# A two-layer trunk kernel: the barrier at a layer's end replaced by counting semaphores, and the result stored by tiles

## What was changed

- The local semaphores are in three groups. GpSimd clears 83 of them ahead of its scatter of gates, 13 in the gather of rows, and 19 at the layer's end; `y_done`, `x_added` and `mix_rstd_ready` are never cleared and count on through the layers.
- The barriers behind the first and the last stage are gone, as is the wait at the loop's end; an engine goes around the loop and waits for `cleared` there.
- VectorE signals every finished tile of X; ScalarE takes that tile's squares at once. Tile 0's factor is made by itself, the other three together. At the kernel's start the table load is moved ahead of the wait for the constants.
- ScalarE starts to split the normed input when the first half of its rows is ready for all tokens.
- SyncE stores the result as four transfers of 512 KB, each behind its tile's signal.

```diff
         @block.sync
             with nc.sync.Fori(0, DEPTH) as l:
+                sp.wait_ge(w_free[0], l * N_PAIRS + 1)
+                sp.sem_inc(layer_entered, 1)
                 for p in range(MIX_GROUPS):
                     q, s = p // 2, p % 2
+                    if p == 1:
+                        sp.wait_ge(x_added, l * NT + NT)
+                        sp.sem_inc(layer_entered, 1)
+                        sp.wait_ge(cleared, l + 1)
+                        sp.sem_inc(layer_entered, 1)
...
-                sp.wait_ge(stage_done, 4 * (S_PEER + 1))
-                layer_end(sp, l)
-            sp.dma_start(out.rearrange("(t p) d -> p t d", p=P), X[:]).then_inc(out_stored, 16)
-            sp.wait_ge(out_stored, 16)
+                sp.sem_inc(layer_left, 1)
+            for t in range(NT):
+                sp.wait_ge(x_added, NT * DEPTH + t + 1)
+                sp.dma_start(out[t * P:(t + 1) * P, :], X[:, t, :]).then_inc(out_stored, 16)
+            sp.wait_ge(out_stored, 16 * NT)
...
         @block.tensor
+            pe.sem_inc(y_done, 2 * NG)
             with nc.tensor.Fori(0, DEPTH) as l:
+                pe.wait_ge(cleared, l + 1)
                 norm_transposes(0, NT)
-                stage_end(pe, l, S_NORM1)
...
-                stage_end(pe, l, S_PEER)
-                layer_end(pe, l)
+                pe.drain().then_inc(layer_left, 1)
...
         @block.scalar
             act.dma_start(cst[:], consts).then_inc(const_loaded, 16)
+            ln_exp_tables()
             act.wait_ge(const_loaded, 16)
             act.dma_start(par[:], params[0]).then_inc(par_loaded, 16)
-            ln_exp_tables()
             for t in range(NT):
                 act.wait_ge(x_loaded[t], 16)
                 squares(t, X[:, t:t + 1], 1)
-            rstd(0, NT)
+                if t == 0:
+                    rstd(0, 1).then_inc(mix_rstd_ready, 1)
+            rstd(1, NT - 1).then_inc(mix_rstd_ready, NT - 1)
             with nc.scalar.Fori(0, DEPTH) as l:
+                act.wait_ge(cleared, l + 1)
-                act.drain().then_inc(rstd_ready, NT)
+                act.sem_inc(rstd_ready, NT)
                 split_w(l, 0, 0, EARLY, cols=16, ring_idle=True)
-                stage_end(act, l, S_NORM1)
...
-                split_source(x_hi, hT)
+                act.wait_ge(mix_first_half, 1)
+                for c in range(DC // 2):
+                    split_x(x_hi, hT, c)
+                act.wait_ge(gained, NT)
+                for c in range(DC // 2, DC):
+                    split_x(x_hi, hT, c)
...
-                stage_end(act, l, S_PEER)
-                squares(0, X, NT)
-                rstd(0, NT)
-                layer_end(act, l)
+                act.drain().then_inc(layer_left, 1)
+                for t in range(NT):
+                    act.wait_ge(x_added, l * NT + (NT + t + 1))
+                    squares(t, X[:, t:t + 1], 1)
+                    if t == 0:
+                        rstd(0, 1).then_inc(mix_rstd_ready, 1)
+                rstd(1, NT - 1).then_inc(mix_rstd_ready, NT - 1)
...
         @block.vector
             with nc.vector.Fori(0, DEPTH) as l:
+                dve.wait_ge(cleared, l + 1)
...
-                norm(0, X, NT, "mix", hT)
-                stage_end(dve, l, S_NORM1)
+                norm(0, X, NT, "mix", hT, ready=lambda t: (mix_rstd_ready, l * NT + (t + 1)), first_half=mix_first_half)
...
+                dve.drain().then_inc(x_added, 1)
+                dve.sem_inc(layer_left, 1)
+                v.tensor_scalar(layer_rows, layer_rows, float(NEXP_HI * P), None, ALU.add)
                 for i in range(2 * NG):
                     t, half = i // 2 + 1, i % 2
-                    dve.wait_ge(y_done, i + 1)
+                    dve.wait_ge(y_done, l * (2 * NG) + (2 * NG + i + 1))
                     xs = X[:, t, half * 512:(half + 1) * 512]
-                    v.tensor_tensor(xs, PS[:, i, :], xs, ALU.add)
-                v.tensor_scalar(layer_rows, layer_rows, float(NEXP_HI * P), None, ALU.add)
-                stage_end(dve, l, S_PEER)
-                layer_end(dve, l)
+                    last = v.tensor_tensor(xs, PS[:, i, :], xs, ALU.add)
+                    if half:
+                        last.then_inc(x_added, 1)
...
         @block.gpsimd
+            pool.sem_inc(cleared, 1)
             with g.Fori(0, DEPTH) as l:
+                pool.wait_ge(y_done, l * (2 * NG) + 2 * NG)
+                pool.sem_inc(layer_entered, 1)
                 g.memset(raw[:, 0:12, 0:CONV_K - 1], 0.0).then_inc(pad_zeroed, 1)
-                lows(0, 0, range(WCHUNKS), cols=16)
-                stage_end(pool, l, S_NORM1)
-                split_w(0, 0, cols=16, first=WCHUNKS)
+                split_w(0, 0, cols=16)
...
                 stage_end(pool, l, S_PQ)
+                for s in until_pick:
+                    pool.sem_clear(s)
...
                 for k in range(N_SLOTS):
                     gather_row(k)
+                    if k == PAIR:
+                        for s in until_peer:
+                            pool.sem_clear(s)
...
-                stage_end(pool, l, S_PEER)
-
                 pool.wait_ge(layer_left, 4 * l + 4)
                 pool.sem_inc(layer_entered, 1)
-                for s in local:
+                for s in until_end:
                     pool.sem_clear(s)
                 pool.sem_inc(cleared, 1)
```

More of the change, by code:

```diff
@@ L319, in trunk_kernel, with lsem @@
         layer_left, cleared, layer_entered = sem("layer_left"), sem("cleared"), sem("layer_entered")
-        local = []
-        def lsem(name):
+        y_done, x_added, mix_rstd_ready = sem("y_done"), sem("x_added"), sem("mix_rstd_ready")
+        until_pick, until_peer, until_end = [], [], []
+        def lsem(name, group=until_pick):
             s = sem(name)
-            local.append(s)
+            group.append(s)
             return s
-        stage_done = lsem("stage_done")
+        stage_done = lsem("stage_done", until_end)
+        mix_first_half = lsem("mix_first_half")
         rstd_ready, hn_ready, transposed, gained = lsem("rstd_ready"), lsem("hn_ready"), lsem("transposed"), lsem("gained")
@@ L352, in trunk_kernel @@
         xg_done, xg_stored = lsem("xg_done"), lsem("xg_stored")
-        sc_done, sc_stored = lsem("sc_done"), lsem("sc_stored")
-        gate_diff, gate_exp, picks_ready = lsem("gate_diff"), lsem("gate_exp"), lsem("picks_ready")
-        zeros_ready, gates_zeroed, scatter_room = lsem("zeros_ready"), lsem("gates_zeroed"), lsem("scatter_room")
+        sc_done, sc_stored = lsem("sc_done"), lsem("sc_stored", until_peer)
+        gate_diff, gate_exp, picks_ready = lsem("gate_diff", until_peer), lsem("gate_exp", until_peer), lsem("picks_ready", until_peer)
+        zeros_ready, gates_zeroed, scatter_room = lsem("zeros_ready"), lsem("gates_zeroed"), lsem("scatter_room", until_peer)
         x_hi_ready, x_lo_ready = lsem("x_hi_ready"), lsem("x_lo_ready")
@@ L359, in trunk_kernel @@
         bc_done = lsem("bc_done")
-        index_ready, macs_done = lsem("index_ready"), lsem("macs_done")
+        index_ready, macs_done = lsem("index_ready", until_end), lsem("macs_done", until_end)
         act_gathered = [sem("act_gathered0"), sem("act_gathered1")]
         row_gathered = [sem(f"row_gathered{r}") for r in range(GATHERS)]
-        act_saved = [lsem("act_saved0"), lsem("act_saved1")]
-        u_loaded = [lsem(f"u_loaded{r}") for r in range(U_RING)]
-        v_loaded = [lsem(f"v_loaded{r}") for r in range(QUAD)]
@@ L366, in trunk_kernel @@
[L366 to L371, removed]
+        act_saved = [lsem("act_saved0", until_end), lsem("act_saved1", until_end)]
@@ new lines, in trunk_kernel @@
+        u_loaded = [lsem(f"u_loaded{r}", until_peer) for r in range(U_RING)]
+        v_loaded = [lsem(f"v_loaded{r}", until_end) for r in range(QUAD)]
+        gate_loaded = [lsem("gate_loaded0", until_end), lsem("gate_loaded1", until_end)]
+        saved_loaded = [lsem("saved_loaded0", until_end), lsem("saved_loaded1", until_end)]
+        uhi_ready, ulo_ready, vhi_ready, vlo_ready = lsem("uhi_ready", until_peer), lsem("ulo_ready", until_peer), lsem("vhi_ready", until_end), lsem("vlo_ready", until_end)
@@ L374, in trunk_kernel @@
+        act_done, gelu_done, wt_ready, whi_ready, wlo_ready = (lsem("act_done", until_peer), lsem("gelu_done", until_peer), lsem("wt_ready", until_end),
+                                                               lsem("whi_ready", until_end), lsem("wlo_ready", until_end))
+        tile_used = lsem("tile_used", until_end)
         XP_MIX, XP_OUT, XP_MEM, XP_MQ, XP_MO, XP_PQ = 0, DC, 2 * DC, 2 * DC + DC // 2, 3 * DC + DC // 2, 4 * DC + DC // 2
-        (S_NORM1, S_PROJ, S_KQ, S_INV, S_SCAN, S_ONORM, S_FOX, S_XPROJ, S_XNORM,
-         S_XATT, S_OUT2, S_NORM3, S_PQ, S_PICK, S_PEER) = range(15)
+        (S_PROJ, S_KQ, S_INV, S_SCAN, S_ONORM, S_FOX, S_XPROJ, S_XNORM,
+         S_XATT, S_OUT2, S_NORM3, S_PQ, S_PICK) = range(13)
@@ L382, in stage_end @@
```

(11 more changed lines are left out.)

## The program it belongs to

```python
for l in range(DEPTH):                       # DEPTH = 2
    h = rms_norm(x, mix_norm[l])
    x = x + hybrid_mixer(h, w_in[l], ...)    # gated DeltaNet heads beside forgetting attention
    h = rms_norm(x, xattn_norm[l])
    x = x + memory_cross_attention(h, mem, ...)
    h = rms_norm(x, ffn_norm[l])
    x = x + peer_ffn(h, w_pq[l], sub_keys[l], expert_u[l], expert_v[l])   # 16384 experts, top 16 of 8 heads

def rms_norm(x, gain):
    xf = x.astype(jnp.float32)
    y = xf * lax.rsqrt(jnp.mean(xf * xf, axis=-1, keepdims=True) + EPS)
    return (y * gain.astype(jnp.float32)).astype(x.dtype)
```

## The kernel as it stood

| | |
|---|---|
| measured, median of 3 | 4134.83 us |
| the profiled execution's own time | 4134.36 us |
| its span | 4131.7 us |
| granted TensorE clock, share of full | 0.964 |
| TensorE matmul busy | 3897.2 us (94%) |
| VectorE busy | 2416.6 us (58%) |
| ScalarE busy | 1552.8 us (38%) |
| GpSimd busy | 2208.4 us (53%) |
| chain that ended last | PE 82%, issue 7%, POOL 4%, DVE 3% |

### Its profile

The page is one execution under the profiler, slowest core; times in us unless marked ns, Lnnn a source line. Parts: engine busy times, 40 slices in busy tenths (PEclk is TensorE's granted clock), DMA queues, the critical chain, the costliest instruction groups (busy, mean ns, idle before and its releaser), DMA issues.

```text
span 4131.7 us, 56643 instructions
## 1 busy us (share of the span) xinstructions
PE 3897.2 (94%) x18260; PEld 3185.8 (77%) x18260; DVE 2416.6 (58%) x4343; ACT 1552.8 (38%) x2379; POOL 2208.4 (53%) x1784
## 2 busy tenths in 40 slices
PE   8978998999999989999989789989999999899997
PEld 6767867887888878888767778678878888788886
DVE  4455333698942229888754553327979322388886
ACT  3414433333444433333334244333444444333332
POOL 3341432247767647777443415232577666477773
PEclk9979999999999999999999889999999999999999
DMA  3721211144444459999627112112444444599995
GB/s 132 243 93 32 95 69 61 70 153 131 146 153 145 145 169 382 355 356 351 242 104 269 67 31 102 62 72 77 154 128 149 150 145 145 201 377 348 355 355 223
DMA packets 312360, 727.25 MB, mean 176 GB/s; under 512 B 54960, under 2 KB 149264, under 8 KB 306576
## 3 DMA queue, kind: packets, MB, share of 16 engines
q1 hardware_dynamic: 192432, 514.08, 36.5%
q0 software_dynamic: 69920, 136.92, 9.0%
q10 hardware_dynamic: 49856, 74.42, 4.9%
HBM read 605.30 MB, written 119.98 MB: 176 GB/s over the span
## 4 chain that ended last, share of the span: by engine, by line
PE 82%; issue 7%; POOL 4%; DVE 3%; ACT 2%; POOLq 1%; DMA 1%; DVEq 1%; ACTq 0%
PE PS L510 24%; PE PS L511 24%; PE PS L512 24%; POOL w_lo L1965 3%; PE PS L695 1%; PE PS L681 1%; PE PS L822 1%; PE PS L902 1%; PE PS L942 1%; PE PS L699 1%; PE PS L912 1%; PE PS L569 1%; PE PS L844 1%; PE PS L810 1%; ACT junk L1009 0%
## 5 line engine op out<-in xcount | busy, mean ns | idle before, releaser
L2059 POOL DMA_INDIRECT gates_dram<-gate_value,gate_place x768 | 849.9, 1107 | 513.1 <-issue 236.7
L510 PE MATMUL PS<-h_hi,u_hi 128*128 128x512 f32 x2048 | 799.1, 390 | 10.9 <-DVE u_lo L1771 8.7
L511 PE MATMUL PS<-h_lo,u_hi 128*128 128x512 f32 x2048 | 798.3, 390 | 0.0
L512 PE MATMUL PS<-h_hi,u_lo 128*128 128x512 f32 x2048 | 798.2, 390 | 0.0
L1965 POOL TENSOR_TENSOR w_lo<-wring,w_hi 128x512 fp32r<-128x512 f32 (+1 forms) x352 | 455.0, 1301 | 639.6 <-ACT w_hi L1032 637.4
L510 PE MATMUL PS<-v_hi,g_hi 128*128 128x512 f32 x1536 | 602.4, 392 | 23.7 <-DVE g_lo L1922 23.7
L1771 DVE TENSOR_TENSOR u_lo<-u_raw,u_hi 128x1024 fp32r<-128x1024 f32 x256 | 312.4, 1223 | 515.5 <-ACT u_hi L1349 507.6
L511 PE MATMUL PS<-v_lo,g_hi 128*128 128x512 f32 x1536 | 601.5, 392 | 0.0
L512 PE MATMUL PS<-v_hi,g_lo 128*128 128x512 f32 x1536 | 601.2, 391 | 0.0
L1349 ACT ACTIVATE u_hi<-u_raw 128x1024 fp32r<-128x1024 f32 x256 | 271.5, 1061 | 752.0 <-PE PS L512 739.4
L1393 ACT ACTIVATE v_hi<-v_raw 128x1024 fp32r<-128x1024 f32 x256 | 271.4, 1060 | 568.9 <-PE PS L512 546.9
(11 more groups left out here) (327 smaller groups left out, 6000.1 us busy)
## 6 DMA issues: line engine op xcount, KB each, us to landing
u_raw<-in_expert_u SPq DMA_DIRECT2D x256, 512.0 KB
v_raw<-in_expert_v SPq DMA_DIRECT2D x256, 512.0 KB, 3.7
wring<-in_weights SPq DMA_DIRECT2D x42, 2048.0 KB, 8.0
acts_dram<-act_ring ACTq DMA_DIRECT2D x256, 256.0 KB, 2.0
gates_dram<-zeros SPq DMA_DIRECT2D x6, 8192.0 KB, 54.4
gates<-gates_dram SPq DMA_DIRECT2D x64, 768.0 KB, 8.0
saved<-acts_dram SPq DMA_DIRECT2D x64, 768.0 KB, 12.8
gates_dram<-gate_value,gate_place POOLq DMA_INDIRECT x768
```

The lines of the kernel that those rows point to most:

```text
L510: mm(bank_ap, a_hi, b_hi, start=first, stop=False)
L511: mm(bank_ap, a_hi, b_lo, start=False, stop=False)
L512: return mm(bank_ap, a_lo, b_hi, start=False, stop=final)
L2059: g.indirect_dma_start(gates_by_place, bass.IndirectOffsetOnAxis(gate_place[:, t, k:k + 1], 0), gate_value[:, t, k:k + 1], None).then_inc( ...
```

## Timing with the edit

Faster: a run takes 0.72% less time than it did.

The changed kernel takes 4106.64 us (median of 4 runs, 4101.93 to 4107.85), the kernel before 4135.68 us beside it: the ratio is 0.9928, with a 95% interval of 0.9915 to 0.994. It is faster by 29 us, or 0.7%. The profiled execution took 4107.48 us, with a span of 4105.6 us at a granted clock of 0.967.

A forecast was written before the change was run, and what follows sets the result against it. TensorE's products fill 94% of the span, so the change acts where TensorE stands still. Start 3, layer's end 14.4 and end 16.4 sum to 33.8 us: 4134.8 - 33.8 = 4101 us, range 4093 to 4111.

The forecast's parts named there:

- three places of the gain: Where TensorE stands still: the start 3 us, between the layers 14.4 us, behind the last product 16.4 us.
- the gain at the layer's end is handed on whole: Between the layers: the full 14.4 us gained at the layer's end was counted in the kernel's time.
- only the last tile's store follows the additions: Kernel's end: just the last 512 KB follow, 3.7 us plus 0.4 us for the issue, ending near 4115.3.
- The layer's end: Between the layers: scaling starts near 2060, 13.8 us earlier, and the first-half signal gives 0.6 more: 14.4 us.
- only the way around the loop left: Layer's end: squares follow the additions by tile, clearing runs beside the loop; what stays is bound by 3.4 us.
- the earlier signal for the first half of the rows: Between the layers, after the scaling: this signal was estimated to give 0.6 us more.
- The end: Behind the last addition: only the last tile's 512 KB follow, so the end comes near 4115.3, 16.4 us earlier.
- The start: Kernel's start: table load runs during the wait and the first tile's factor follows its own sum; 3 us saved.
- The first tile's early factor: Kernel's start: it follows its own sum, so only the chain from the second tile counts; within the 3 us.
- feared to stall the expert stage: Clearings in GpSimd's scatter and gather stall 8 us per layer, other gains shrink to 16: 4135 us; within 0.2% 0.03, slower 0.01.

## Looking back

### Why the prediction held, and which terms missed

The kernel was forecast at 4101 us, 33.8 us below the 4134.8 us known then, within 4093 to 4111, and took 4106.64 us: 29.0 us below the runs of the kernel before beside it. The three places of the gain were right. Two steps failed, both on the same thing, a drain on GpSimd: that the gain at the layer's end is handed on whole, and that at the kernel's end only the last tile's store follows the additions.

**The main cause of the gain is that two chains, run one after the other with nothing beside them, are gone: the factors for the next layer, and the clearing of 115 semaphores.** Before, the chain of waits between the layers read 5.4 us of squares and factors, 7.7 us of clearing on GpSimd and then the way around the loop: 17.2 us from the last addition to the next scaling, now 3.4 us. The same two stood between the last addition and the store, 20.5 us to the end of the span, now 5.2. Those two places are 28.9 us. That this is nearly the 29.0 us measured is chance: in the profiled executions, which lie 26.1 us apart, 3.5 us from the start came on top, and 6.2 us were lost again behind the second layer's first scaling.

Runs show a share of each. With all semaphores cleared at the layer's end again, and nothing else undone, the first gap was 7.7 us and the second 11.4 us, and the kernel took 4114.51 us. With the factors alone put back ahead of the clearing they were 7.8 and 11.5 us, and the kernel took 4115.03 us. Added up, that is 8.7 of the 13.7 us gained in the first gap. No run put back both at once, or the wait at the loop's end, which kept the way around behind the clearing (3.22 us of the chain before); that they make up the rest is read from the chain and not shown by a run. In the second gap these two runs show less than it seems: 6.2 and 6.3 us were added there through GpSimd's last drain, which comes behind the clearings, while the store no longer waited for either.

**The layer's end: forecast 14.4 us, right at the scaling, wrong at the first wide product.** The forecast let the scaling start 13.8 us earlier in relation to the last addition, with only the way around the loop left, and took 3.4 us for it from the gap between SyncE's issue and VectorE's start. Measured: 13.7 us, with 3.29 us in which VectorE issues nothing after its jump back. The size was partly luck, as it came from another engine's row: VectorE's own way began earlier, at 2070.14, 3.7 us ahead of the scaling. From the scaling to TensorE's first product of the layer another 0.7 us were gained (0.6 forecast for the earlier signal for the first half of the rows; no run put that back alone), 14.4 us in all. But the step from there on, that the gain is handed on whole, failed: 2.9 us were lost before the first wide product, the first with 128 columns of weights.

**What the forecast missed: the barrier that was dropped contained a drain that was needed somewhere.** GpSimd's first drain behind the gathers of a layer took 3.9 to 8.4 us in these profiles. In the kernel before it was the barrier's, 7.0 us long, hidden behind TensorE's products. Without it the next drain on GpSimd took 4.2 us in front of the second layer's weights, where TensorE waited 3.13 us for it and was then granted 1.2 GHz for the products from 2078 to 2081; and at the kernel's end the drain took 3.9 us and set the end, 1.8 us after SyncE had seen the last store land. With one more drain right behind the last gather, that drain took 8.4 and 7.4 us beside TensorE's products, the two others 0.34 and 0.05 us, the wide products came 2.9 us earlier after the scaling, the end 1.6 us earlier after the last addition, and the kernel took 4096.29 us. From the rows, the drain is worth about 6 us: 2.9, 1.6, and some 1.6 us of half clock (nine products from 2077.70 on took 3.65 us; at their usual spacing of 0.23 us it is 2.07). The medians differ by 10.4 us. Of the rest, 2.6 us are the stretch up to the first layer's end; it was just as short (2050.0 and 2050.2 us) in two kernels without the added drain, so this part is not the drain's.

**What lies behind the first wide product was taken as unchanged, and was not.** In the profiled executions the stretch from there to the last addition grew by 4.1 us, from 2019.1 to 2023.2. For the same 9074 products TensorE was busy 3.4 us longer in it (1932.6 to 1936.0 us); it was granted 1.2 GHz for 126.3 us of it, before for 119.5. Some 1.6 us of that are the half clock behind GpSimd's drain; why the clock was lower elsewhere stays open. With the early drain the stretch took 2020.4 us.

**The end: forecast 16.4 us, measured 15.2.** The forecast took 3.7 us for the last store, the median of the 512 KB value loads, and 0.4 us for its issue, 4.1 us behind the last addition. The tiles of the store took 2.8 us to land (median), less than that; it was GpSimd's drain that made it 5.2 us. The step that failed is that nothing but the store follows the additions. With the drain put early the end followed the last addition by 3.6 us. Storing by tiles is the smaller part of this gain: with one store of 2 MB (6.7 us) in that same kernel it was 7.1 us, in a single execution.

**The start: forecast 3 us, measured 3.3 to 4.4.** The table load now runs at 1.34, while the constants are loaded, and TensorE's first product came at 21.87 instead of 25.16: 3.3 us, and 4.4 us at the first wide product (33.76 to 29.40). At the first layer's end 3.5 us of it were left in the changed kernel's profile, and 5.9 to 6.7 us in those of the four kernels of the runs told here, which differ from it up to there on GpSimd at most; for that difference no cause in the code was found. The first tile's early factor was not used at once: it was ready at 9.4, but its scaling waited for the parameters until 11.83.

**The clearing ahead of the scatter and in the gathers was feared to stall the expert stage** by 8 us a layer. With those clearings moved back to the layer's end, the second layer's stretch from the first wide product to the last addition took 2021.9 us, and with them in place 2020.4 to 2024.2 us in four profiles: a stall of 8 us would stand out, and none shows.

### What to carry to other kernels

Between two rounds of a loop, list what runs one after the other with no other engine at work, and move each item beside something: here 5.4 us of factors and 7.7 us of clearing went, and the 3.3 us of the jump back stayed. Before dropping a barrier, look for what its own instructions did on the way: a drain that was free in its old place comes due at the next one, and has then to be put, on purpose, where its engine idles. A gain at one engine's first product is only a gain when the engines that feed its next products have come earlier as well.

### What the runs showed of the hardware that was not expected

GpSimd's first drain behind a layer's 256 indirect gathers cost microseconds even when it came late: 7.0 us right behind them, still 4.2 us when it came 46 us after the last one was issued, 8.4 and 7.4 us where it was put back, and 0.05 us at the kernel's end where another had gone before. GpSimd's own arithmetic does not explain the 4.2 us, as the instruction before that drain took 0.22 us. What the drain waits for no row shows. GpSimd's clearings come 0.067 us apart (115 from 2062.2 to 2069.8), so that a hundred of them count as a stage of their own.
